# A streaming encoder layer on 8 cores: the key norms of the attention heads chained, four lags lengthened, and four kinds of copies moved from VectorE to ScalarE

## The chip, the cores and the metric

The program runs on all 8 cores of one Trainium2 chip. The prompt's 512 frames are cut over cores 0 to 6, core 7 does the 64 new frames of the running stream; each core owns 74 frames and also computes keys and values for a window of 512. The time is that of the slowest core, in device microseconds (us).

## The reference

One layer, with weights shared by prompt and sample (f32 throughout):

```python
h = rmsnorm(x) * (1 + scale(c)) + shift(c)
q, k, v, f, g_a, glu, g_b, m_a, m_b = split(h @ w_in)
q, k = rmsnorm(q), rmsnorm(k)                       # per head of 128
F = cumsum(log_sigmoid(f + b_f))
attn = softmax(q @ k.T / sqrt(128) + F_q - F_k, causal) @ v     # 8 heads
cv = silu(layernorm(depthwise_causal(glu_lin * sigmoid(glu_gate), width=31)))
merged = sigmoid(m_a) * ((attn * silu(g_a)) @ w_oa) + sigmoid(m_b) * ((cv * silu(g_b)) @ w_ob)
y = x + gate(c) * (merged @ w_out)
```

Keys, values, log forget values and the last 30 rows of the convolution are outputs too. The sample attends to 1024 cached rows besides its own.

## The kernel before

All weights come from HBM once, as a stream of 338 pieces of 128x1024 (512 KB), listed in `STREAM`, through a ring of 12 slots, `w_raw`, that SyncE (SP) fills in order. A slot is loaded again when the piece in it has been used. TensorE multiplies in three products that make up an f32 one: ScalarE rounds a piece to `w_hi` (L702), VectorE subtracts for `w_lo` (L875), and TensorE takes hi by hi, hi by lo and lo by hi. ScalarE and VectorE run some 7 pieces ahead of TensorE.

The stream in order: 64 pieces that make scale and shift, mixed with the weights of the first keys and values (span up to 161 us; their products also go on four strips of 32 columns of TensorE, L1232); then the gate logits (L1281); then the projections in chunks of 8 pieces (q, ga, gl, gg, gb, each twice), in which the later heads' key and value pieces and 32 pieces for `gate` (a running sum on VectorE, L888) are mixed; then the merge gates ma, mb; the products with w_oa, w_ob (pa, pb); and w_out. I call the part from 161 to 480 us the middle: the attention of all 8 heads runs there, between the pieces.

What is not a piece's own work is a stage. `make_plan` gives each stage a place n in the stream, per engine; an engine walks through n = 80, 81, ..., doing its stages of n and then its conversions. Within an engine the order is fixed, and a stage that waits holds up all behind it. The helper `follows(us, n)` gives the place by which TensorE has had that many us of planned work, `begins` the next one after them; the lags in the plan are such numbers.

A head t goes through: `k_square` (ScalarE, sq and sq_hi), `k_square_low` (VectorE, sq_lo), `k_sum` (TensorE, L1333), `k_root` (ScalarE), `k_inverse` twice and `k_norm` (VectorE, kn, L1083), `k_join` (adds cached keys `past_k`, L1089), `scores` (TensorE, L1352 to L1355), `score_max` (VectorE), `exp` (ScalarE, probs), `turn_probs` (TensorE transposes, L1362), then the copies of the turned probabilities from PSUM to `p_t`: 444 columns on ScalarE (L829), 148 and 74 on VectorE (L1114, L1115), `values` (TensorE, L1371), `attend` (VectorE). `v_tok` turns values and adds cached ones (`past_v`). `past_k` and `past_v` of head t+1 are loaded after the scores and values of head t. The key chain of head t+1 starts one place after the scores of head t. GpSimd does the depthwise convolution in two halves (L680, L686), about 276 to 356 and 406 to 480 us.

Of the kernel before, what the change touches and what calls it, by code (L numbers as in the profile page):

```python
# [25 lines left out]
F32 = mybir.dt.float32  # L26
# [62 lines left out]
F_ROWS = 2 * H  # L89
# [6 lines left out]
def make_plan():  # L96
# [92 lines left out]
    for name, c in [u[1:3] for u in stream if u[0] == "chunk" and u[3] == 0]:  # L189
        n = where["chunk", name, c, PIECES - 1]  # L190
        if name == "q":
# [8 lines left out]
            at("dve", n + 1, "q_cols", c)  # L200
# [5 lines left out]
        if name == "gg":  # L206
# [4 lines left out]
            at("dve", n + 1, "conv_in", c)  # L211
            if c:
                at("sp", n + 3, "store_conv", c)
# [10 lines left out]
    start, b, d = first + 1, bias, first  # L224
# [10 lines left out]
    for t in range(H):  # L235
        start = max(start, kept.get((t, 0), first))
        at("act", start, "k_square", t)
        at("dve", start, "select", t)
        n = begins(0.6, start - 1)
        at("dve", n, "k_square_low", t)  # L240
        n = follows(2.4, n)
        pe(n, 0.5, "k_sum", t)
        at("act", n + 1, "k_root", t)
        n = begins(2, n)
        at("dve", n, "k_inverse", t, 0)
        n = begins(1, n)
# [8 lines left out]
        b = max(follows(3, n), queries[t // HC], bias, follows(2, d + 1))  # L255
# [45 lines left out]
    for j in range(KT // HC):  # L301
        n = where[(("pb", 1, 1), ("pa", 2, 1), ("pb", 2, 1), ("pa", 3, 1))[j]]
        pe(n, 0.9, "gate_sum", j)
        at("dve", n + 1, "gate_row", j)
# [46 lines left out]
def build(nc, a, o):  # L351
    ctx = ExitStack()
    with ctx:
# [95 lines left out]
        pick = sb("pick", [P, 2])  # L449
        kv_at = room(4 * HEADS0 * 2 * WIN)  # L450
# [14 lines left out]
        f_rows = place("f_rows", [F_ROWS, WIN], pr_at)  # L465
# [4 lines left out]
        wf = place("wf", [P, KT, F_ROWS], pt_at + 4 * KT * H, F32R)  # L470
        v_tok = sb("v_tok", [P, ST, P])
        kn_at = room(8 * WIN)
        assert pt_at + 4 * KT * (H + F_ROWS) <= kn_at + 8 * WIN
# [26 lines left out]
        wf_hi_ready, wf_ready, f_done, qgs_ready = sem("wf_hi_ready"), sem("wf_ready"), sem("f_done"), sem("qgs_ready")  # L500
# [144 lines left out]
        def _(pool):  # L645
# [4 lines left out]
            pool.memset(c_pad[:], 0.0).then_inc(padded, 1)  # L650
            pool.memset(pick[:], 0.0).then_inc(padded, 1)
# [43 lines left out]
        def _(act):  # L695
# [23 lines left out]
            act.activation(wf[:, :, 0:H], wf_in[:], ACT.Copy).then_inc(wf_hi_ready, 1)  # L719
# [28 lines left out]
            def stage(what, *arg):  # L748
# [16 lines left out]
                if what == "q_root":  # L765

                    c, = arg
                    act.wait_ge(q_summed, c + 1)
                    act.activation(q_sum[:], q_sum[:], ACT.Sqrt, scale=1.0 / P, bias=eps_c[0:OWN]).then_inc(q_rooted, 1)
                if what == "sigmoid":  # L770
# [53 lines left out]
                if what == "probs_first":  # L824
# [767 lines left out]
```

## Time and profile before

| | before |
|---|---|
| median of 3 runs | 674.96 us (672.0 to 676.22) |
| the profiled execution | 668.0 us |
| its slowest core (1): first to last instruction | 666.3 us |
| spans of cores 0 to 7 | 657.4, 666.3, 653.1, 660.1, 663.5, 658.6, 655.2, 662.8 us |
| TensorE busy, core 1 | 601.9 us (90%) |
| VectorE busy | 494.1 us (74%) |
| ScalarE busy | 374.4 us (56%) |
| GpSimd busy | 157.5 us (24%) |
| moved from and to HBM | 192.53 MB, mean 289 GB/s |
| w_lo (L875), VectorE | 242 x 1301 ns |
| w_hi (L702), ScalarE | 242 x 1049 ns |

PE is TensorE, DVE VectorE, ACT ScalarE, POOL GpSimd. A product's span in the profile is longer than the step to the next one, as they are pipelined: six of 512 columns take 1.40 us. "Idle before, releaser" names what ended an engine's idle time. The granted clock is given as a share of 2.4 GHz.

### The profile page before, as it was taken

The page shows a single profiled execution, that of the slowest core. Times are in us where ns is not written, and L with a number is a line of the kernel's source. Part 1 is how long each engine was busy: PE and PEld are TensorE (multiplying, and loading weights), DVE is VectorE, ACT ScalarE, POOL GpSimd, SP SyncE. Part 2 cuts the span into 40 slices and gives each one's busy share as a digit, 9 for nine tenths or more (in the row PEclk, how much of TensorE's full clock was granted, in tenths as well). Part 3 has the DMA queues.
Part 4 walks back from the last instruction along what each step waited for, and adds up shares of the span by engine and source line. Part 5 has one row for each costly group of instructions (what it writes and reads, how often), then busy time and mean ns, then how long its engine had stood idle before and what let it go on. Part 6 is the DMA issues. An engine that isn't in the chain of part 4 may idle for free. (4 is left out here: it accounts for less than half of the span.)

```text
span 666.3 us, 8451 instructions; the slowest of 8 cores (653.1 to 666.3 us)
## 1 busy us (share of the span) xinstructions
PE 601.9 (90%) x3114; PEld 402.7 (60%) x3114; DVE 494.1 (74%) x535; ACT 374.4 (56%) x443; POOL 157.5 (24%) x146
## 2 busy tenths in 40 slices
PE   6479998999998998989779899699999999799987
PEld 4136666766676776666457576566666556456554
DVE  2633333337499877789986798878889798999896
ACT  4433333337747548274370766456678987576673
POOL 2000000000000000399993006999700000200000
PEclk9669999999999999999798999899999999999999
DMA  8999999999799999699685999566999999999994
GB/s 228 305 335 307 337 330 325 330 332 319 226 288 292 283 298 312 202 312 307 200 272 141 308 292 294 220 206 215 277 330 327 324 333 335 306 338 332 324 354 161
DMA packets 56937, 192.53 MB, mean 289 GB/s; under 512 B 9966, under 2 KB 10350, under 8 KB 56383
## 3 DMA queue, kind: packets, MB, share of 16 engines
q1 hardware_dynamic: 56896, 191.99, 90.5%
q8 instruction: 25, 0.41, 0.2%
q14 instruction: 16, 0.13, 0.1%
HBM read 190.62 MB, written 1.34 MB: 288 GB/s over the span
## 5 line engine op out<-in xcount | busy, mean ns | idle before, releaser
L875 DVE TENSOR_TENSOR w_lo<-w_raw,w_hi 128x1024 fp32r<-128x1024 f32 (+1 forms) x242 | 308.0, 1301 | 100.3 <-ACT w_hi L702 99.3
L702 ACT ACTIVATE w_hi<-w_raw 128x1024 fp32r<-128x1024 f32 (+1 forms) x242 | 248.5, 1049 | 166.6 <-DMA w_raw<-in_w 103.2
L680 POOL TENSOR_TENSOR taps<-ext,conv_w 128x296 f32<-128x296 f32 x62 | 71.3, 1151 | 326.2 <-DVE ext L1050 321.7
L1434 PE MATMUL ps<-w_hi,h_hi 128*74 128x512 f32 (+1 forms) x288 | 115.0, 399 | 1.6 <-DVE w_lo L875 1.6
L1434 PE MATMUL ps<-w_hi,h_lo 128*74 128x512 f32 (+1 forms) x288 | 113.3, 393 | 0.0
L1434 PE MATMUL ps<-w_lo,h_hi 128*74 128x512 f32 (+1 forms) x288 | 113.0, 393 | 0.0
L686 POOL TENSOR_TENSOR acc<-taps,acc 128x296 f32<-128x296 f32 x58 | 75.2, 1297 | 0.0
L1434 PEld LDWEIGHTS ps<-w_hi,h_hi 128*74 128x74 f32 (+1 forms) x288 | 42.9, 149 | 25.6 <-DVE w_lo L875 3.9
L1415 PE MATMUL ps<-h_hi,w_hi 128*128 128x512 f32 x144 | 57.1, 397 | 0.0
L1434 PEld LDWEIGHTS ps<-w_lo,h_hi 128*74 128x74 f32 (+1 forms) x288 | 42.7, 148 | 23.6
L1415 PE MATMUL ps<-h_hi,w_lo 128*128 128x512 f32 x144 | 56.2, 391 | 0.0
L1415 PE MATMUL ps<-h_lo,w_hi 128*128 128x512 f32 x144 | 56.1, 389 | 0.0
L1434 PEld LDWEIGHTS ps<-w_hi,h_lo 128*74 128x74 f32 (+1 forms) x288 | 42.8, 149 | 20.6
L1232 PE MATMUL ps<-w_raw,c_pad 128*32 128x256 f32 x512 | 38.8, 427 | 12.1 <-DMA w_raw<-in_w 10.7
L1261 PE MATMUL ps<-h_hi,w_hi 128*128 128x512 f32 x112 | 46.5, 416 | 0.0
L1261 PE MATMUL ps<-h_lo,w_hi 128*128 128x512 f32 x112 | 44.5, 397 | 0.0
L1261 PE MATMUL ps<-h_hi,w_lo 128*128 128x512 f32 x112 | 44.5, 397 | 0.0
L888 DVE SCALAR_TENSOR_TENSOR gate_acc<-w_raw,c_silu,gate_acc 128x1024 f32<-128x1024 f32 x30 | 43.5, 1450 | 0.0
L735 ACT ACTIVATE x_t<-x_t,shift_s,scale_c 128x448 f32<-128x448 f32 x16 | 12.2, 759 | 43.5 <-DVE scale_c L932 43.5
L1232 PEld LDWEIGHTS ps<-w_raw,c_pad 128*32 128x32 f32 x512 | 14.4, 117 | 35.1 <-DMA w_raw<-in_w 21.3
L1415 PEld LDWEIGHTS ps<-h_hi,w_hi 128*128 128x128 f32 x144 | 27.0, 188 | 6.1 <-issue 0.3
L1415 PEld LDWEIGHTS ps<-h_hi,w_lo 128*128 128x128 f32 x144 | 27.0, 188 | 5.8
(197 smaller groups left out, 787.4 us busy)
## 6 DMA issues: line engine op xcount, KB each, us to landing
w_raw<-in_w SPq DMA_DIRECT2D x322, 512.0 KB, 9.4
w_raw<-in_w_kv SPq DMA_DIRECT2D x16, 448.0 KB, 11.4
past_v<-in_past_v SPq DMA_DIRECT2D x8, 576.0 KB, 7.8
x_t<-in_x SPq DMA_DIRECT2D x4, 1024.0 KB, 11.9
past_k<-in_past_k SPq DMA_DIRECT2D x8, 512.0 KB, 8.2
x_own<-in_x_own SPq DMA_DIRECT2D x4, 128.0 KB
out_y<-y_out SPq DMA_DIRECT2D x4, 128.0 KB
ext<-in_state SPq DMA_DIRECT2D x1, 416.0 KB, 11.0
```

The costliest lines, as they stand in the source:

```text
L680: pool.tensor_tensor(taps[:, w % 2], ext[:, four, w:w + OWN], conv_w[:, four, w:w + 1].broadcast_to([P, HC, OWN]), ALU.mult).then_inc(conv ...
L686: pool.tensor_tensor(acc[:] if w < W else cv[:, four], taps[:, (w - 1) % 2], acc[:] if w > 1 else conv_w[:, four, W:W + 1].broadcast_to([P ...
L702: act.activation(w_hi[:, s % PARTS, 0:w], w_raw[:, n % RING, 0:w], ACT.Copy).then_inc(hi_ready, 1)
L735: act.activation(x_t[:, k, slots], x_t[:, k, slots], ACT.Identity, scale=scale_c[:, k:k + 1], bias=shift[:, k:k + 1]).then_inc(h_ready, 1)
L875: dve.tensor_tensor(w_lo[:, n % RING, 0:w], w_raw[:, n % RING, 0:w], w_hi[:, s % PARTS, 0:w].bitcast(F32), ALU.subtract).then_inc(lo_ready, 1)
L888: ins = dve.scalar_tensor_tensor(out=dst, in0=w_raw[:, n % RING], scalar=c_silu[:, k:k + 1], in1=dst, op0=ALU.mult, op1=ALU.add)
L1232: mm = pe.matmul(ps[TC * j:TC * (j + 1), B_SS, 0:2 * P], c_pad[:, CK * q + kk], w_raw[:, n % RING, 2 * P * j:2 * P * (j + 1)], start=(q == ...
L1261: mm = pe.matmul(ps[:, j], w[:, P * j:P * (j + 1)], x[:, k], start=(k == 0 and m == 0), stop=(k == KT - 1 and m == 2))
L1415: mm = pe.matmul(ps[:, B_KV], w[:, P * kk:P * (kk + 1)], x[:, k], start=(k == 0 and m == 0), stop=(k == KT - 1 and m == 2))
L1434: mm = pe.matmul(ps[0:WIN - first, chunk_bank(name, c)], x[:, k, first:WIN], w[:, CW * kk:CW * (kk + 1)], start=(k == 0 and m == 0), stop= ...
```

## The change

Five parts, all in one diff:

1. The copies of the turned probabilities are all three on ScalarE (`turned_probs`); VectorE keeps the reciprocal of the sums (`probs_inverse`), which no longer waits for the transposes.
2. The query columns (`q_cols`), the convolution's last input rows (`conv_tail`) and the four gate rows (`gate_row`) are copied by ScalarE.
3. The key chain of head t+1 is started one place after the norm of head t (`squares`), and no longer after its scores; only `k_norm` itself keeps its place behind them.
4. Lags: sum of squares 2.4 to 7 (for t > 0), squares' low part 0.6 to 2.5, inverse 2 to 3.5, scores 3 to 6, transposed probabilities 4 to 6, values 4 to 8.
5. The gate logits: `wf` is plain f32, padded to 32 columns with zeros (a memset on GpSimd); four tiles of the contraction go side by side on four strips of columns, and `pick_f` (from `ident`) adds the strips up when the logits are turned.

```diff
-    start, b, d = first + 1, bias, first
+    start, squares, b, d = first + 1, first + 1, bias, first
     for t in range(H):
-        start = max(start, kept.get((t, 0), first))
-        at("act", start, "k_square", t)
+        n = max(squares, kept.get((t, 0), first))
+        at("act", n, "k_square", t)
         at("dve", start, "select", t)
-        n = begins(0.6, start - 1)
+        n = begins(2.5 if t else 0.6, n - 1)
         at("dve", n, "k_square_low", t)
-        n = follows(2.4, n)
+        n = follows(7 if t else 2.4, n)
         pe(n, 0.5, "k_sum", t)
         at("act", n + 1, "k_root", t)
-        n = begins(2, n)
+        n = begins(3.5 if t else 2, n)
         at("dve", n, "k_inverse", t, 0)
-        n = begins(1, n)
+        n = begins(1.5, n)
         at("dve", n, "k_inverse", t, 1)
-        n = begins(1, n)
+        n = max(begins(1, n), start)
         at("dve", n, "k_norm", t)
+        squares = n + 1
...
-        b = max(follows(3, n), queries[t // HC], bias, follows(2, d + 1))
+        b = max(follows(6 if t else 3, n), queries[t // HC], bias, follows(2, d + 1))
...
-        n = max(follows(4, e), n + 1)
+        n = max(follows(6, e), n + 1)
         pe(n, 0.6, "turn_probs", t)
-        at("act", n + 1, "probs_first", t)
-        at("dve", n + 1, "probs_second", t)
-        d = max(follows(4, n + 1), gated[t // HC])
+        at("act", n + 1, "turned_probs", t)
+        at("dve", n + 1, "probs_inverse", t)
+        d = max(follows(8, n + 1), gated[t // HC])
...
+            pool.memset(wf[:], 0.0).then_inc(wf_zeroed, 1)
...
+                if what == "q_cols":
+                    c, = arg
+                    act.wait_ge(turned, turn_done("q", c))
+                    act.activation(qn[:, HC * c:HC * (c + 1)].rearrange("p h q -> p (h q)"), ps[:, B_TURN, 0:HC * OWN], ACT.Identity, scale=q_gs[:]).then_inc(qn_ready, 1)
...
+                if what == "conv_tail":
+                    act.wait_ge(u_ready, c + 1)
+                    act.activation(tail[:, HC * c:HC * (c + 1)], ext[:, HC * c:HC * (c + 1), EXT - PADW:EXT], ACT.Copy).then_inc(tail_ready, 1)
...
+                    full = KEY_T - 7
                     act.activation(p_t[:, 0:6].rearrange("p j q -> p (j q)"), ps[:, B_SC, 0:6 * OWN], ACT.Copy).then_inc(pt_ready, 1)
+                    act.activation(p_t[:, 6:6 + full].rearrange("p j q -> p (j q)"), ps[:, B_SC + 1, 0:full * OWN], ACT.Copy).then_inc(pt_ready, 1)
+                    act.activation(p_t[0:LAST_T, KEY_T - 1], ps[0:LAST_T, B_SC + 1, full * OWN:(full + 1) * OWN], ACT.Copy).then_inc(pt_ready, 1)
...
+                if what == "gate_row":
+                    act.wait_ge(gate_summed, c + 1)
+                    act.activation(gate_row[:, CW * c:CW * (c + 1)], ps[0:OWN, B_F + c % 2], ACT.Copy).then_inc(gate_ready, 1)
...
-            for k in range(KT):
+            strips = P // TC
+            for k0 in range(0, KT, strips):
                 for m, x in enumerate((h_hi, h_lo)):
-                    mm = pe.matmul(ps[0:F_ROWS, B_SS], wf[:, k], x[:, k], start=(k == 0 and m == 0), stop=(k == KT - 1 and m == 1))
+                    for j in range(strips):
+                        mm = pe.matmul(ps[TC * j:TC * (j + 1), B_SS], wf[:, k0 + j], x[:, k0 + j].bitcast(F32),
+                                       start=(k0 == 0 and m == 0), stop=(k0 == KT - strips and m == 1))
```

The removed stages of VectorE are the same copies, as `tensor_copy` or `tensor_scalar`.

How this moves instructions. First VectorE around the values of head 2, before: the copies to p_t, the inverse, norm and attention of heads 3 and 2 in turn.

```order
L1109 RECIPROCAL stat_inv<-stat_sum 74x1
L1114 COPY p_t<-ps 128x148
L1115 COPY p_t<-ps 64x74
L1076 RECIPROCAL sq<-sq 128x256
L875 TENSOR_TENSOR w_lo<-w_raw,w_hi 128x1024
L888 SCALAR_TENSOR_TENSOR gate_acc<-w_raw,c_silu,gate_acc 128x1024
L1015 RECIPROCAL q_sum<-q_sum 74x4
L1016 TENSOR_TENSOR nat<-ps,q_sum 74x512
L1076 RECIPROCAL sq<-sq 128x256
L875 TENSOR_TENSOR w_lo<-w_raw,w_hi 128x1024 x2
L1083 SCALAR_TENSOR_TENSOR kn<-kv_raw,qk_g,sq 128x512
L1123 SCALAR_TENSOR_TENSOR y_a<-ps,stat_inv,y_a 74x128
```

And in the changed kernel (L898 is w_lo, L911 the gate sum, L1096 k_norm, L1102 k_join, L1082 sq_lo, L1122 the reciprocal, L1130 attend):

```order
L1096 SCALAR_TENSOR_TENSOR kn<-kv_raw,qk_g,sq 128x512
L898 TENSOR_TENSOR w_lo<-w_raw,w_hi 128x1024
L1122 RECIPROCAL stat_inv<-stat_sum 74x1
L911 SCALAR_TENSOR_TENSOR gate_acc<-w_raw,c_silu,gate_acc 128x1024
L1102 TENSOR_TENSOR kn<-kn,past_k 128x448
L898 TENSOR_TENSOR w_lo<-w_raw,w_hi 128x1024 x2
L1082 TENSOR_TENSOR sq_lo<-sq,sq_hi 128x512
L898 TENSOR_TENSOR w_lo<-w_raw,w_hi 128x1024
L911 SCALAR_TENSOR_TENSOR gate_acc<-w_raw,c_silu,gate_acc 128x1024
L898 TENSOR_TENSOR w_lo<-w_raw,w_hi 128x1024
L1031 TENSOR_REDUCE q_sum<-z_sig 74x4
L1130 SCALAR_TENSOR_TENSOR y_a<-ps,stat_inv,y_a 74x128
```

The norm and the join of head 3 now stand around head 2's reciprocal, and the low squares of head 4 ahead of the attention of head 2; no copy to p_t is left.

Then ScalarE at the same place, before (L829 the one copy to p_t, L810 and L811 the squares of the next head's keys):

```order
L764 ACTIVATE z_sig<-ps 74x512
L702 ACTIVATE w_hi<-w_raw 128x1024 x2
L799 ACTIVATE kv_raw<-ps 128x512
L829 ACTIVATE p_t<-ps 128x444
L702 ACTIVATE w_hi<-w_raw 128x1024
L769 ACTIVATE q_sum<-q_sum,eps_c 74x4
L702 ACTIVATE w_hi<-w_raw 128x1024 x7
L810 ACTIVATE sq<-kv_raw 128x512
L811 ACTIVATE sq_hi<-kv_raw 128x512
```

In the changed kernel (L846 to L848 the copies, L826 and L827 the squares, L706 w_hi):

```order
L838 ACT_TABLE_LOAD
L838 ACTIVATE probs,stat_sum<-ps,stat_neg 74x1088
L706 ACTIVATE w_hi<-w_raw 128x1024 x3
L846 ACTIVATE p_t<-ps 128x444
L847 ACTIVATE p_t<-ps 128x148
L848 ACTIVATE p_t<-ps 64x74
L826 ACTIVATE sq<-kv_raw 128x512
L827 ACTIVATE sq_hi<-kv_raw 128x512
L706 ACTIVATE w_hi<-w_raw 128x1024 x2
L769 ACTIVATE z_sig<-ps 74x512
L706 ACTIVATE w_hi<-w_raw 128x1024 x2
```

The squares of head 4 stand right behind the copies of head 2, where they stood behind eight conversions.

Last, TensorE at the gate logits: before, 32 products of 16 columns, the first four of them:

```order
L1281 MATMUL ps<-h_hi,wf 16x512
L1281 MATMUL ps<-h_lo,wf 16x512
L1281 MATMUL ps<-h_hi,wf 16x512
L1281 MATMUL ps<-h_lo,wf 16x512
L1281 MATMUL ps<-h_hi,wf 16x512
```

and in the changed kernel all eight sets of four:

```order
L1286 MATMUL ps<-h_hi,wf 32x512 x4
L1286 MATMUL ps<-h_lo,wf 32x512 x4
L1286 MATMUL ps<-h_hi,wf 32x512 x4
L1286 MATMUL ps<-h_lo,wf 32x512 x4
L1286 MATMUL ps<-h_hi,wf 32x512 x4
L1286 MATMUL ps<-h_lo,wf 32x512 x4
L1286 MATMUL ps<-h_hi,wf 32x512 x4
L1286 MATMUL ps<-h_lo,wf 32x512 x4
```

Thirty-two instructions stay thirty-two, but each set of four writes four different strips.

## Rows read from the trace of the kernel before

**Rows 1.** Windows of core 1 by stage; columns as in the first line of rows 2.

```profile
161.00:276.00 115.00, 110.45 (x535) 77.83 (x534) 91.78 (x104) 68.50 (x79) 0.00 (x0) 1.00 0.90 275
276.00:356.00 80.00, 68.25 (x314) 48.64 (x312) 69.19 (x65) 40.50 (x47) 76.30 (x62) 0.94 0.80 250
356.00:406.00 50.00, 46.74 (x225) 34.16 (x224) 39.36 (x44) 26.19 (x30) 0.69 (x2) 1.00 0.95 282
406.00:480.00 74.00, 67.71 (x327) 47.81 (x326) 62.13 (x56) 44.35 (x50) 71.58 (x61) 0.98 0.74 239
480.00:662.00 182.00, 174.01 (x771) 105.41 (x769) 161.29 (x158) 132.26 (x143) 5.12 (x2) 1.00 0.97 320
```

**Rows 2.** Windows of core 1 and then of core 2, and both spans.

```profile
core 1: us, PE busy (x) PEld busy (x) DVE busy (x) ACT busy (x) POOL busy (x), PEclk, DMA share, GB/s
...
161.00:480.00 319.00, 293.15 (x1395) 208.44 (x1394) 262.48 (x264) 179.54 (x205) 148.58 (x124) 0.98 0.85 261
...
161.00:480.00 319.00, 305.56 (x1473) 217.57 (x1472) 275.79 (x280) 192.34 (x221) 162.60 (x124) 0.99 0.87 276
...
core 1: 666.3 us, clock 0.970
core 2: 653.1 us, clock 0.966
```

**Rows 3.** Who waited for whom, 161 to 480 us: us in total, times, longest.

```profile
DVE w_lo L875 <- ACT w_hi L702: 40.2, 21, 7.1
...
PE ps L1371 <- DVE p_t L1115: 12.6, 4, 5.1
...
PE ps L1333 <- DVE sq_lo L1069: 8.6, 4, 3.3
...
PE ps L1352 <- issue: 4.6, 1, 4.6
```

**Rows 4.** Timeline at one stall of the value products: start, length, engine, instruction.

```profile
341.91 0.53 ACT L829 ACTIVATE p_t<-ps 128x444 f32<-128x444 f32 x1
...
349.69 0.29 DVE L1114 COPY p_t<-ps 128x148 f32<-128x148 f32 x1
349.90 0.22 DVE L1115 COPY p_t<-ps 64x74 f32<-64x74 f32 x1
...
350.17 1.81 PE L1371 MATMUL ps<-v_tok,p_t 128*74 128x128 f32 x8 [4.07 <-DVE p_t L1115]
```

**Rows 5.** Timeline at the stall of the scores.

```profile
320.17 1.23 DVE L1089 TENSOR_TENSOR kn<-kn,past_k 128x448 f32<-128x448 f32 x1
...
321.50 1.16 PE L1352 MATMUL ps<-g_rows,sel 128*74 128x512 f32 x3 [4.58 <-issue]
```

**Rows 6.** Chain of work: value products behind a stall and without one.

```profile
350.17 3.96 PE ps L1371 x18
...
389.48 2.11 PE ps L1371 x18
```

**Rows 7.** Gate logits, conditioning strips, a full f32 product, a ScalarE copy.

```profile
L1281 PE MATMUL ps<-h_hi,wf x16: 388/392/397, 161.6 to 168.5; 128*16 128x512 f32 x16
...
L1232 PE MATMUL ps<-w_raw,c_pad 128*32 128x256 f32 x512 | 38.8, 427 | 12.1 <-DMA w_raw<-in_w 10.7 <-DVE scale_c L932 1.1
...
L789 ACT ACTIVATE gb_t<-ps 128x296 f32<-128x296 f32 x2 | 0.8, 420 | 4.8 <-PE ps L1308 4.8
...
584.98 0.86 PE ps L1390 x2
```

**Rows 8.** Chain of work: a projection piece and a key piece.

```profile
376.46 1.40 PE ps L1434 x6
377.86 5.45 PE ps L1415 x24
```

**Rows 9.** DMA issues: KB each, median us to landing.

```profile
past_v<-in_past_v SPq DMA_DIRECT2D x8, 576.0 KB, 7.8
...
past_k<-in_past_k SPq DMA_DIRECT2D x8, 512.0 KB, 8.2
```

More of the change, by code:

```diff
@@ L211, in make_plan @@
             at("dve", n + 1, "conv_in", c)
+            at("act", n + 2, "conv_tail", c)
             if c:
@@ L303, in make_plan @@
         pe(n, 0.9, "gate_sum", j)
-        at("dve", n + 1, "gate_row", j)
+        at("act", n + 1, "gate_row", j)
         n = where["pb", j, H // CK - 1]
@@ L449, in build @@
         pick = sb("pick", [P, 2])
+        pick_f = sb("pick_f", [P, H])
         kv_at = room(4 * HEADS0 * 2 * WIN)
@@ L823, in stage @@
                                    bias=stat_neg[0:OWN], accum_out=stat_sum[0:OWN]).then_inc(exp_done, 1)
-                if what == "probs_first":
+                if what == "turned_probs":
                     t, = arg
@@ L949, in _ @@
                     dve.tensor_scalar(q_gs[:], qk_g[:, 0:1], SCALE, None, ALU.mult).then_inc(qgs_ready, 1)
-                    dve.wait_ge(wf_hi_ready, 1)
-                    dve.tensor_tensor(wf[:, :, H:2 * H], wf_in[:], wf[:, :, 0:H].bitcast(F32), ALU.subtract).then_inc(wf_ready, 1)
+                    dve.wait_ge(masks_ready, 4)
+                    dve.tensor_reduce(pick_f[:], ident[:].rearrange("p (j h) -> p h j", j=P // TC)[:, 0:H], AX.X, ALU.add).then_inc(picked, 1)
                     dve.wait_ge(g_hi_ready, 1)
@@ L1019, in stage @@
                     dve.sem_inc(chunk_read, 1)
-                if what == "q_cols":
-                    c, = arg
-                    dve.wait_ge(turned, turn_done("q", c))
-                    if c == 0:
-                        dve.wait_ge(qgs_ready, 1)
-                    dve.tensor_scalar(qn[:, HC * c:HC * (c + 1)].rearrange("p h q -> p (h q)"), ps[:, B_TURN, 0:HC * OWN], q_gs[:], None, ALU.mult).then_inc(qn_ready, 1)
-                    dve.wait_ge(qn_ready, c + 1)
-                    dve.sem_inc(turn_read, 1)
                 if what == "attn_gate":
@@ L1103, in stage @@
                                       ALU.add).then_inc(turn_read, 1)
-                if what == "probs_second":
+                if what == "probs_inverse":
                     t, = arg
@@ L1109, in stage @@
                     dve.reciprocal(stat_inv[0:OWN], stat_sum[0:OWN]).then_inc(inv_ready, 1)
-                    dve.wait_ge(tr_done, t + 1)
-                    if t:
-                        dve.wait_ge(av_done, t)
-                    full = KEY_T - 7
-                    dve.tensor_copy(p_t[:, 6:6 + full].rearrange("p j q -> p (j q)"), ps[:, B_SC + 1, 0:full * OWN]).then_inc(pt_ready, 1)
-                    dve.tensor_copy(p_t[0:LAST_T, KEY_T - 1], ps[0:LAST_T, B_SC + 1, full * OWN:(full + 1) * OWN]).then_inc(pt_ready, 1)
                 if what == "attend":
@@ L1292, in turn @@
                     pe.wait_ge(v0_kept, 2)
+                    pe.wait_ge(picked, 1)
                     for st in range(ST):
-                        for m in range(2):
-                            mm = pe.matmul(ps[:, B_TURN, H * st:H * (st + 1)], f_rows[:, P * st:P * (st + 1)], ident[0:F_ROWS, H * m:H * (m + 1)], start=(m == 0), stop=(m == 1))
+                        mm = pe.matmul(ps[:, B_TURN, H * st:H * (st + 1)], f_rows[:, P * st:P * (st + 1)], pick_f[:], start=True, stop=True)
                 elif what == "v":
```

27 lines of the change are left out of this document (14 added, 13 removed).

## The prediction

> **What bounds the kernel now.** I read the windows by stage first, for what each engine does in each. From 161 us (the first keys done) to 480 us (attention done) TensorE is busy in all but 25.8 us, while the DMA is idle for 10%, 20%, 5% and 26% of the four stretches and VectorE for 11 to 23 us in each; after 480 us the DMA share is 0.97 [rows 1]. So the DMA sets the pace at the end and TensorE in the middle: a ring slot is loaded again only when TensorE has read it. Over all cores, core 1 has 293.15 us of TensorE in those 319 us and core 2 has 305.56, so 12.4 us more idle, and core 1 ends 13.2 us later (666.3 against 653.1) [rows 2]. Idle time of TensorE in the middle thus reaches the end one for one; that is my main evidence.
>
> The table of waits names this idle: 12.6 us in front of the value products for `p_t` of L1115 (4 times), 8.6 us in front of the key sums for `sq_lo` (4), 4.6 us in front of one set of scores [rows 3], together all of the 25.8. For the why I read the timeline around one stall. ScalarE had its part of `p_t` at 342.4; VectorE's two copies began at 349.7, and TensorE sat 4.07 us until 350.17 [rows 4]. VectorE was not waiting for those scores, it had other work ahead in its queue. The scores stall is the same: `kn` was joined from 320.17 on, while TensorE had been free since 321.50 - 4.58 = 316.9 [rows 5]. And after such a stall the work itself is slow: the values took 3.96 us behind the stall at 350 and 2.11 us at 389 [rows 6], with a mean granted clock of 0.94 in 276 to 356 us against 1.00 around it [rows 1].
>
> **The change part by part.**
>
> *The turned probabilities on ScalarE.* Three copies in a row there: 0.53 us measured; the other two read 148 and 74 columns, and VectorE takes 0.29 and 0.22 for them [rows 4]. On ScalarE 296 columns take 0.42 and 444 take 0.53 [rows 4, 7], so 0.30 and 0.24 along that slope; bounds 0.22 and 0.53. `p_t` would have stood complete at 341.91 + 1.07 = 343.0, where TensorE wanted it at 346.1. All 12.6 us go, also before the added lag (8 us of TensorE work instead of 4) counts.
>
> The Trainium skill (TensorEngine Tiling, PSUM Bottleneck) says to use both ScalarE and VectorE for emptying PSUM, which speaks against this part. By it each of the 8 heads would lose 0.54 us, 4.3 us in all and 658 for my forecast; here the row of the second engine shows the division as what came last, since that engine's queue was 7.8 us behind.
>
> *More lag and the chain head on head.* The sum of squares of keys is asked for 7 us of TensorE work behind `sq_lo`, not 2.4; the longest stall there is 3.3 [rows 3], so 8.6 goes. The norm of head t+1 is begun behind the norm of head t and the scores follow its join by 6 us, not 3. The one stall of 4.6 is 1.6 us longer than the 3 us added, but the join also no longer stands behind head t's whole softmax; I take it as gone.
>
> *The clock.* Two value products behind a stall cost 3.96 - 2.11 = 1.85 each (the other is at 428 us), the scores, with somewhat more work in them, an estimated 2.3: 6.0 us. No stall, no loss.
>
> *The gate logits.* Before, the 16 products of h_hi start from 161.6 to 168.5, each with one of h_lo behind it: 6.9 / 15 x 16 = 7.4 us [rows 7]. Now 8 sets of four column strips in plain f32. A set's price: a full product of f32, 128x512, takes 0.86 [rows 7], so 6.9 in all if the four strips run together. They did in the rows of the conditioning: 512 records, 38.8 us, 64 pieces, so 0.61 a piece for four strips of 256 columns [rows 7]; doubled for 512 columns that is 1.2 a set and 9.7 in all as an upper bound. One behind the other it would be 32 x 0.86 = 27.5. I take 6.9, nearest to what the pieces show once the overlap of their ends is left out. The turn of the logits drops from 8 products to 4; 1 us. Together 1.3 us, on TensorE's path. The zeroing of `wf` on GpSimd and the sum that makes `pick_f` lie in the first 30 us, where TensorE waits for other things; about 0.5 us if that cover were gone.
>
> *VectorE's relief.* It loses 8 x 0.51 (`p_t`), two query copies, two tails and four gate rows, some 9 us of work, 6 of them before 480. ScalarE takes them; it is busy 40 of 80 us in the stretch where it is tightest for VectorE [rows 1]. They cost nothing as long as that slack covers them, and 9 us or less without it.
>
> *What gets later or tighter.* (a) ScalarE's key squares now stand right behind VectorE's norm of the head before, so ScalarE waits for VectorE seven times, with weight conversions of the stream queued behind it. VectorE converts the low parts of what ScalarE already did meanwhile, so I take 0.3 us each, 2 in all. (b) Heads come every 14 pieces of the stream instead of about 17. The next cached keys are asked for after one head's scores and needed at the join 7 pieces later, where there were 12 to 14: four pieces of 1.4 and one of 5.45 [rows 8], 11 us, against a landing of 8.2 (cached values: 7.8, with about 8 us) [rows 9]. VectorE would wait there, 0 to 3 us a head; I take 3 in all, as it trails TensorE by some us itself. (c) In 276 to 356 us GpSimd's convolution makes VectorE slower: 69.19 us for 65 instructions, against 39.36 for 44 behind it; it has only 10.8 us idle there [rows 1]. TensorE's 11.75 of idle and 4.2 of clock loss there can't all be won: 4 back, plus half a head of work that moves into this stretch. (d) Small new waits for `w_lo`, as VectorE's lead shrinks when TensorE no longer pauses: 3.
>
> Sum on core 1: 25.8 + 6.0 + 1.3 = 33.1 won, 2 + 3 + 4 + 3 = 12 given back, 21 left. The span of 666.3 becomes 645.3; with the 1.7 us around it 647.0 for the profiled execution's 668.0. The median of the runs shown is 7.0 above that execution, so **654**. Core 2 has less to win but also less to end from: 653.1 less its 13.4 of idle, about 4 of clock and 1.3 is 634, as core 1's ceiling (666.3 - 33.1 = 633). The slowest core should be any of them.
>
> **The rivals.**
> - *VectorE and the DMA fill the gap.* TensorE's idle in the two convolution stretches (11.75 and 6.3 [rows 1]) comes back as waits for `w_lo`, with its clock loss of 6.0; only 33.1 - 24 = 9 us are won: 666. For it: VectorE is busy 86% and 84% there. Against it: part of its own idle is time in which it waited for ScalarE, which waited for slots that TensorE held (40.2 us in the middle [rows 3]).
> - *Everything is won.* No give-back: 642. Against it: the DMA share would pass 0.95 in the middle, and a transfer is never ahead of its slot.
> - *ScalarE blocks (slower).* If (a) is wrong and the wait for VectorE's norm delays the weight conversion by as much as VectorE trails, 4.6 us at the join at 321 [rows 5], TensorE idles that long seven times, 32 us, each with 1.85 of clock loss, 13: against the 33 won that is +12, 687. It decides once the block is longer than the lead with which low parts stand ready for TensorE. Against it: ScalarE is idle for 39.5 of the 80 us in which VectorE trails most [rows 1].
> - *The strips don't run together.* +20.6 on the 654: 675, no change.
>
> **How the numbers follow.** My case 0.52, with a range of its own from 643 to 665; VectorE and DMA fill the gap 0.22; all won 0.11; ScalarE blocks 0.11; strips one by one 0.04. The range of 642 to 670 leaves out the slower case and the outer parts of the others, about 2 in 10. What can be told from no change is about 1% (6.7 us). Faster by more than that: 0.52 + 0.11 + half of the 0.22 and a little over, 0.75; within 1%: the rest of that case and the strips, 0.14; slower 0.11.
>
> **What would show it.** Right: no wait of TensorE for `p_t` and next to none for `sq_lo`; TensorE's clock at 1.00 from 276 to 356 us; eight sets of logits in about 7 us (wrong: 27); DMA share near 0.9 or more in the middle; the first merge-gate piece 15 to 25 us earlier. The small waits of (b) show as VectorE idle in front of the join and of `v_tok`. The first rival shows as TensorE waiting for `w_lo` between 270 and 480; the slower one as ScalarE idle in front of the key squares and VectorE idle for `w_hi` behind it. The prediction is wrong if another wait of over 10 us in all stands in front of TensorE in the middle.

## The result, and the profile after

The changed kernel takes 663.37 us (median of 4 runs, 662.91 to 665.92) where the kernel before takes 673.48; the ratio is 0.9856, 95% interval 0.9806 to 0.9905. That is 10 us faster, where 20 were predicted (654). The time lies inside the range of 642 to 670, but half of the expected gain is missing.

The windows of core 1 by stage, in the changed kernel (columns: us, busy time of PE, its weight loads, DVE, ACT and POOL with counts, granted clock, DMA share, GB/s), and the middle of cores 1 and 2:

```profile
161.00:276.00 115.00, 112.65 (x570) 77.87 (x568) 91.24 (x100) 71.58 (x89) 0.00 (x0) 0.99 0.92 278
276.00:356.00 80.00, 71.88 (x343) 52.13 (x342) 76.38 (x66) 44.85 (x59) 71.89 (x56) 0.94 0.85 266
356.00:406.00 50.00, 49.08 (x242) 37.16 (x241) 44.54 (x43) 25.48 (x31) 12.48 (x10) 1.00 0.93 284
406.00:480.00 74.00, 74.00 (x356) 50.46 (x356) 68.91 (x54) 54.91 (x65) 72.04 (x51) 1.00 0.93 290
480.00:660.00 180.00, 161.23 (x694) 96.92 (x691) 148.38 (x139) 118.62 (x131) 13.73 (x11) 0.97 0.91 297
...
161.00:480.00 319.00, 307.62 (x1504) 217.62 (x1503) 281.07 (x261) 196.82 (x242) 156.41 (x115) 0.98 0.90 279
...
161.00:480.00 319.00, 308.16 (x1516) 217.42 (x1516) 279.38 (x260) 196.68 (x242) 156.70 (x115) 0.98 0.92 280
```

Against [rows 1] the middle is what was hoped for: TensorE idles 11.4 us from 161 to 480 us, not 25.8, and the stretch from 406 to 480, which had 6.3 of it, has none. The DMA share rose from 0.85 to 0.90. The last window is one that the prediction did not look at for new waits: TensorE was busy in all but 8 of 182 us there before, and is now idle in 18.8 of 180, with the DMA share down from 0.97 to 0.91. Core 2, which was ahead by 12.4 us of TensorE work [rows 2], now has the same busy time as core 1.

The waits of core 1, first of 161 to 480 us and then of 476 to 506 (engine and line, who it waited for: us in total, times, longest):

```profile
DVE w_lo L898 <- ACT w_hi L706: 28.0, 22, 3.3
...
PE ps L1308 <- DVEq L1066: 4.4, 1, 4.4
...
PE ps L1357 <- DVE y_a L1130: 3.5, 2, 2.6
...
PE ps L1357 <- DVE g_rows L1025: 2.3, 1, 2.3
...
PE ps L1338 <- DVE sq_lo L1082: 1.1, 1, 1.1
```

```profile
DVE ch_sum L1140 <- POOL cv L690: 6.9, 1, 6.9
...
PE ps L1317 <- DVE ch_sum L1140: 6.6, 1, 6.6
```

Beside [rows 3]: no wait for `p_t`, 1.1 us for `sq_lo` in place of 8.6. In their stead stand three smaller ones, for `attend` (L1130), for the bank that the turn of the values shares with the turn of the convolution's input (L1066), and for the bias rows; and behind 480 us one that no row of before had. The channel sum (L1140), the first stage of the layer norm over the convolution's result, needs GpSimd's convolution. VectorE stands before it with all low parts of the stream queued behind, and TensorE stands before the product that uses the sum: 6.6 us on core 1, 5.7 to 8.2 us over the cores, on every one.

In the kernel before, the last instruction of the convolution and the channel sum on core 1 were 17.6 us apart (start, length):

```profile
478.56 1.62 POOL L686 TENSOR_TENSOR cv<-taps,acc 128x296 f32<-128x296 f32 x1
...
497.76 1.25 DVE L1133 TENSOR_REDUCE ch_sum<-cv 128x74 f32<-128x592 f32 x1
```

The page of the changed kernel's slowest core (6), busy times and the chain that ended last (each step followed back to what released it), and below it the chain of the kernel before:

```profile
PE 600.2 (91%) x3138; PEld 400.6 (61%) x3138; DVE 497.4 (75%) x511; ACT 376.2 (57%) x466; POOL 174.0 (26%) x147
...
PE 32%; DMA 26%; DVE 17%; POOL 13%; ACT 5%; issue 5%; SPq 2%; POOLq 0%; DVEq 0%; ACTq 0%
```

```profile
PE 33%; DVE 6%; DMA 5%; ACT 2%; issue 2%; ACTq 0%; DVEq 0%
```

GpSimd stands in the chain of the changed kernel with 13%, and in that of before not at all (whose shares add up to 48%, so it reaches back over the last half of the span, in which the second half of the convolution lies). It is busy for 26% of the span, and that is enough: its convolution is one chain with a fixed start (after `conv_in` of the second half, piece 190 of the stream) and a fixed place where it is needed (the channel sum, between pieces 231 and 233).

So I took the start of each piece's first product from the traces, as a mean over the eight cores, for this and for the later runs. The second column is what lies ahead of the second half's input, the third where it runs, the fourth where its result was asked for. Not all of a difference is time won: with the change (and the lags) one set of value products (2.1 us) moved from the third column to the fourth, and the turn of the values, the key sum, the turn of the probabilities and the value products of one more head moved from the third to the second (3.6 us by the figures in the kernel's plan, an estimate).

| kernel, us (mean of 8 cores) | 80 to 190 | 190 to 231 | 231 to 240 | 240 to end | sum | 2nd half of the convolution |
|---|---|---|---|---|---|---|
| before | 228.2 | 92.8 | 13.2 | 156.6 | 490.8 | 398.8 to 477.2 (78.3) |
| changed | 228.5 | 79.0 | 24.5 | 157.0 | 489.0 | 403.0 to 488.3 (85.3) |
| copies alone | 226.8 | 87.3 | 13.2 | 157.9 | 485.2 | 399.6 to 484.8 (85.2) |
| lags alone | 229.6 | 79.3 | 24.6 | 156.8 | 490.4 | 403.9 to 490.1 (86.2) |
| changed, sum 8 pieces later | 229.1 | 79.0 | 15.2 | 158.8 | 482.1 | 404.2 to 494.6 (90.4) |
| changed, turn moved | 222.9 | 81.6 | 23.1 | 156.9 | 484.5 | 399.3 to 485.1 (85.8) |
| changed, both moved | 222.4 | 81.1 | 15.2 | 159.5 | 478.3 | 397.9 to 490.2 (92.3) |

TensorE came to piece 231 at 489.8 us in the kernel before, 12.6 us after the convolution's end; it now comes at 477.6, 10.7 us before it. From 190 to 231 TensorE takes 13.8 us less, of which some 5.7 are moved work; the next nine pieces take 11.3 more, of which 2.1 are moved work.

The convolution's own end moved the other way by 11.1 us. It starts 4.2 us later: 1.6 because TensorE comes to piece 190 later, and 2.6 because VectorE does `conv_in` 3.8 us behind that piece's start and no longer 1.2. And it takes 7.0 us longer. So nearly the whole lead of 12.6 us went to the convolution itself: from 190 to 231 TensorE now needs 79.0 us and GpSimd's half 85.3, where it was 92.8 and 78.3.

A caution on this table: the profiled execution of the kernel before was a quick one, so the sums of two rows can't be subtracted for the gain. Over the 15 executions of it in the first group of runs below, the mean core's span is 666.3 us and the slowest's 672.2; its traced execution has 659.6 and 666.3. For the changed kernel (four executions) the two are 658.7 and 662.2. The mean core thus won 7.6 us, and the slowest 10, as the cores now end within 6.8 us of each other where it was 13.0.

In the third group of runs below, 13 of the 18 executions of the kernel before had a granted clock of 0.93 or less on some cores (671 to 698 us) and are left out; the five that remain average 662.4 us, some 12 less than in the first and the last group, so the four kernels of that group are compared with one another only.

### The profile page after: what moved, and what is told of

The parts are those of the page before. It is cut to its first block, busy times and chain, and to the rows that moved or that the text cites. A ratio compares the mean times of both kernels' runs of the same rounds, so it can differ in the third digit from the quotient of the medians.

```text
span 661.5 us, 8495 instructions; the slowest of 8 cores (655.2 to 661.5 us)
## 1 busy us (share of the span) xinstructions
PE 600.2 (91%) x3138; PEld 400.6 (61%) x3138; DVE 497.4 (75%) x511; ACT 376.2 (57%) x466; POOL 174.0 (26%) x147
## 4 chain that ended last, share of the span: by engine, by line
PE 32%; DMA 26%; DVE 17%; POOL 13%; ACT 5%; issue 5%; SPq 2%; POOLq 0%; DVEq 0%; ACTq 0%
DMA w_raw<-in_w 23%; PE ps L1439 11%; DVE w_lo L898 8%; POOL acc L690 7%; POOL taps L684 6%; PE ps L1264 6%; PE ps L1420 5%; ACT w_hi L706 3%; DMA x_t<-in_x 3%; PE ps L1456 2%; DVE gate_acc L911 2%; DVE sq L1089 2%; PE ps L1469 2%; PE ps L1235 1%; PE ps L1360 1%
## 5 line engine op out<-in xcount | busy, mean ns | idle before, releaser
L898 DVE TENSOR_TENSOR w_lo<-w_raw,w_hi 128x1024 fp32r<-128x1024 f32 (+1 forms) x242 | 315.4, 1332 | 92.5 <-ACT w_hi L706 91.2
L706 ACT ACTIVATE w_hi<-w_raw 128x1024 fp32r<-128x1024 f32 (+1 forms) x242 | 246.9, 1047 | 133.0 <-DMA w_raw<-in_w 90.0
L684 POOL TENSOR_TENSOR taps<-ext,conv_w 128x296 f32<-128x296 f32 x62 | 75.1, 1212 | 318.8 <-DVE ext L1064 314.3
L690 POOL TENSOR_TENSOR acc<-taps,acc 128x296 f32<-128x296 f32 x58 | 88.6, 1527 | 0.0
L1235 PE MATMUL ps<-w_raw,c_pad 128*32 128x256 f32 x512 | 39.2, 427 | 13.6 <-DMA w_raw<-in_w 12.5
L911 DVE SCALAR_TENSOR_TENSOR gate_acc<-w_raw,c_silu,gate_acc 128x1024 f32<-128x1024 f32 x30 | 43.4, 1448 | 0.0
L740 ACT ACTIVATE x_t<-x_t,shift_s,scale_c 128x448 f32<-128x448 f32 x16 | 12.1, 754 | 43.2 <-DVE scale_c L955 43.2
## 6 DMA issues: line engine op xcount, KB each, us to landing
x_t<-in_x SPq DMA_DIRECT2D x4, 1024.0 KB, 12.6
```

The source lines that it names most:

```text
L684: pool.tensor_tensor(taps[:, w % 2], ext[:, four, w:w + OWN], conv_w[:, four, w:w + 1].broadcast_to([P, HC, OWN]), ALU.mult).then_inc(conv ...
L690: pool.tensor_tensor(acc[:] if w < W else cv[:, four], taps[:, (w - 1) % 2], acc[:] if w > 1 else conv_w[:, four, W:W + 1].broadcast_to([P ...
L706: act.activation(w_hi[:, s % PARTS, 0:w], w_raw[:, n % RING, 0:w], ACT.Copy).then_inc(hi_ready, 1)
L898: dve.tensor_tensor(w_lo[:, n % RING, 0:w], w_raw[:, n % RING, 0:w], w_hi[:, s % PARTS, 0:w].bitcast(F32), ALU.subtract).then_inc(lo_ready, 1)
L911: ins = dve.scalar_tensor_tensor(out=dst, in0=w_raw[:, n % RING], scalar=c_silu[:, k:k + 1], in1=dst, op0=ALU.mult, op1=ALU.add)
L1235: mm = pe.matmul(ps[TC * j:TC * (j + 1), B_SS, 0:2 * P], c_pad[:, CK * q + kk], w_raw[:, n % RING, 2 * P * j:2 * P * (j + 1)], start=(q == ...
```

## The experiments

**The channel sum later.** The changed kernel with eight stages, from the channel sum to `conv_low`, planned from a place 8 pieces later:

```diff
-    n = where["chunk", "ma", 1, 5]
+    n = where["chunk", "mb", 1, 5]
     at("dve", n, "channel_tiles", 0)
...
```

> The changed kernel with the eight stages of the layer norm over channels (first channel sum to conv_low) put 8 pieces of the stream later. In the profile of the changed kernel TensorE stands 6.6 us at the first channel sum on core 1, because the convolution on GpSimd ends at 489.4 us while the stream has reached that place at 480. Theory G (GpSimd's convolution is the new bound): the wait goes, with the slower matmuls behind it; 231 to 240 of the stream takes about 14 us again in place of 24, and the time falls by 6 to 10 us from the changed kernel's 663, to 653 to 657 (ratio to the kernel before 0.970 to 0.976). Rival D (the end is set by the DMA of the weights, and the wait only hides in it): no more than 2 us, 661 to 663.

656.32 us, ratio 0.9742 (0.9724 to 0.9761), against 0.9856 for the change. Piece 231 to 240 takes 15.2 us (13.2 and the value product), the wait of TensorE is gone. 7 us come back from one number, so it was no DMA bound that hid behind the wait. In all, this kernel wins 17 of the 20 us that were predicted for the change.

The same edit in the kernel before:

> The same move of the eight stages alone, in the kernel before. There the convolution ends at 480.2 us on core 1 and the stream reaches the first channel sum at 498. Theory G: no wait stands there, so no change, 0.998 to 1.002. If the move itself brought anything (less VectorE work in that stretch, for instance), the ratio would fall below 0.995 and the first run's gain would not be the wait's alone.

674.42 against 673.89, 1.0005 (0.9983 to 1.0027). The move is worth nothing where the convolution is done in time. (This trace is of an execution nearer the median, 671.4 us: 93.5 us from 190 to 231, the convolution's half 79.0 and done 12.1 us ahead.)

**A shorter convolution, nothing moved.** The changed kernel with 24 of the 31 taps (seven are left out of the result; the waits that count taps are changed with it):

```diff
+WT = 24
-                for w in range(W + 1):
-                    if w < W:
+                for w in range(WT + 1):
+                    if w < WT:
...
```

> The changed kernel with 24 of the 31 taps of the convolution; 7 taps are left out of the result, nothing else is moved, and the channel sum stands where the change has it. Each half on GpSimd should take 85 x 24/31 = 66 us, so that the second ends near 470, ahead of the stream (477.6 on the mean core). Theory G (the duration of GpSimd's second half sets when the stream passes that place): no wait at the first channel sum, 231 to 240 of the stream back from 24.5 to 15, the time 653 to 657. Rival M (moving the eight stages won its 7 us because VectorE had less to do there, not by the wait): here those stages haven't moved, so 661 to 663.

0.9778 (0.9756 to 0.9800). The second half took 67.9 us and ended at 466.8, ahead of the stream; 231 to 240 took 15.4. No stage was moved here, so what counts at that place is when GpSimd is done, and not what VectorE has to do there. The ratio is above the 0.9742 of the first run, but the two are from different chips; by the working under the turn of the values, ratios of this group stand some 0.005 higher than those of the first.

**The parts alone.** The copies on ScalarE in the kernel before (two more activations there, two copies less on VectorE), and the planner's numbers alone:

> The kernel before with one part of the change alone: all three copies of the turned probabilities on ScalarE, with the old lags. By the prediction's step the 12.6 us of waits for p_t go, and 3.7 us of slow products behind them; without a new bound that is 16 us on core 1 and 656. Theory G: the part of it won after conv_in of the second half (404 us) is not limited by the convolution as long as the stream reaches the first channel sum after 480 us, so most of it should stay: 660 to 664, ratio 0.980 to 0.986. Rival: the wait moves to the other stages of the same head (attend, sq_lo), then under 5 us, above 668.

> The kernel before with the planner's numbers of the change alone (norm behind norm, key sums 7 us, scores 6 us, turned probabilities 6 us, values 8 us behind), and all copies on the engines of before. By the prediction the longer lag alone (8 us of TensorE work in place of 4 behind the turn) also covers p_t in most heads; sq_lo's 8.6 us go as well. Theory G: 662 to 666, with a wait at the first channel sum of 3 to 8 us. If copies and lags must both be there for a gain, above 669.

Copies 0.9839 (0.9809 to 0.9869), lags 0.9905 (0.9892 to 0.9919). The copies alone bring as much as the whole change. The lags alone carry the stream to piece 231 exactly as the change does (79.3 us from 190), and lose it at the same place. The waits of core 1, copies first:

```profile
PE ps L1330 <- DVE sq_lo L1072: 10.7, 4, 5.0
```

```profile
PE ps L1313 <- DVE ch_sum L1134: 7.9, 1, 7.9
...
PE ps L1353 <- DVE y_a L1124: 4.2, 3, 2.1
...
PE ps L1304 <- DVEq L1053: 3.0, 1, 3.0
```

The copies remove the wait for `p_t` and leave the one for `sq_lo`; the lags remove the first and most of the second (2.0 us). With the copies alone the stream reaches piece 231 at 485.1, where the convolution ends at 484.8, so the lead is used up with no wait yet; what is won beyond that between pieces 190 and 231 is lost at the channel sum. The lags with the late sum:

> The kernel before with the longer lags and the norm chain, all copies on their old engines, and the late channel sum of the first run. Lags alone gave 0.9905 with a wait of up to 9.1 us at the channel sum. Theory G: about 7 us come back here too, 659 to 662, ratio 0.978 to 0.983. The rest to the first run's 0.9742 is then what the copies on ScalarE are worth beside the longer lags: 3 to 5 us by the difference 0.9905 to 0.9856, although the stream's places agree to 1.5 us in both profiles. If the copies are worth nothing beside the lags, 656 to 658.

0.9807 (0.9790 to 0.9823): 0.0098 better than the lags alone on another chip, near the 0.0114 of the first run. The 0.0065 from there to 0.9742 would be what the rest of the change (copies and logits) is worth beside the lags, but 0.9742 is from another chip, and the traces don't show it: 80 to 190, 190 to 231 and 231 to 240 take 229.5, 79.2 and 15.2 us here, and 229.1, 79.0 and 15.2 in the changed kernel with the late sum. By that, the copies and the logits are worth next to nothing once the lags are there.

**The gate logits alone.**

> The kernel before with the gate logits alone in four column strips of plain f32 and their turn in 4 products. The prediction took 0.5 us from the logits and 0.8 from the turn: 1.3 less, ratio 0.998. The profile of the changed kernel has 8 sets at 0.86, 7.0 us for 7.3 before, so 0.999 to 1.001 is as likely. If it costs anything (zeroing wf on GpSimd, the later start of the logits in the changed kernel's profile, 163.4 against 161.1), the ratio is 1.002 to 1.004 and the stream's first piece behind it starts 1 to 2 us later.

0.9987 (0.9971 to 1.0004), 0.9 us less by the ratio: the interval takes in no change, so nothing is shown. In the changed kernel the sets of four strips start about as predicted, 0.86 to 0.88 us apart:

```profile
163.50 1.06 PE L1286 MATMUL ps<-h_hi,wf 128*32 128x512 f32 x8
164.38 1.04 PE L1286 MATMUL ps<-h_lo,wf 128*32 128x512 f32 x8
...
170.50 0.46 PE L1439 MATMUL ps<-w_hi,h_hi 128*74 128x512 f32 x1
```

**The turn of the values.** The 4.4 us wait at L1308 has `conv_in` in front: both turns use one bank, and the plan had put one right behind the other.

```diff
         n = max(begins(0, b), kept.get((t, 1), first), begins(5, d))
+        if ("turn", "u", 0) in stages["pe"].get(n - 1, []) or ("turn", "u", 1) in stages["pe"].get(n - 1, []):
+            n += 3
         pe(n, 0.5, "turn", "v", t)
```

> The kernel of the first run (late channel sum) with one more move: where the turn of a head's values stands right behind the turn of the convolution's input, it goes 3 pieces later. In the profile TensorE stands 4.3 us there, since both turns share one bank and VectorE reads the first late; 134 to 150 of the stream takes 36.7 us against 32.1 before the change. If TensorE's idle time there reaches the end, 3 to 5 us less: 652 to 654. If it is only moved (the convolution's first half is not late, but heads 2 to 5 now come 7 pieces later), or if DMA takes it up, 656 to 658.

0.9727 (0.9712 to 0.9743), the late sum included, against 0.9742 on another chip: not told apart by the ratios. On its own chip, though, this kernel stands 5.1 us below the lags with the late sum (649.3 against 654.4, means), and the last group below measures 5.1 us for this move by itself. Both fit if the copies and logits bring nothing beside the lags and the first run's kernel would have stood near 0.980 on this chip. That it would is worked out, not run; it does say that ratios from different groups can't be compared to better than some 0.005.

**The third group, on one chip.**

> The kernel before with all copies of the turned probabilities on ScalarE (0.9839 alone) and the late channel sum. In the profile of the copies alone the second half of the convolution ends at 484.8 us on the mean core and the stream is at the channel sum at 485.1, so it is just not limited by it. Theory G: the late sum brings nothing here on most cores, 0.980 to 0.985. If the late sum brings 6 us here as well, its worth isn't the wait's: 0.973 to 0.976.

> The changed kernel with the late channel sum (0.9742) and the query columns, the convolution's inputs and the gate rows copied by VectorE again, as before the change. The prediction held them for free (VectorE's relief of some 5 us, no path). By that 0.973 to 0.976. If VectorE's relief counts, as it is busy 77 of 80 us beside the convolution, the ratio rises by the 2 to 3 us of work in the middle: 0.977 to 0.980. If ScalarE's waits behind VectorE (tail <- ext, longest 4.7 us) cost, it falls: 0.970 to 0.973.

> The changed kernel with the turn of the values put 3 pieces behind the turn of the convolution's input, and the channel sum where the change has it. It takes away a stall of 4.3 us of TensorE at 278 us. Theory G: what is won between the two starts of the convolution and its end is lost at the channel sum, so 0.983 to 0.988, as the changed kernel (0.9856), with the wait there longer by 2 to 6 us. If idle time of TensorE reached the end one for one, as the prediction had it, 0.978 to 0.980.

> The turn moved as there, and the first channel sum 13 pieces later than in the change rather than 8. With 8 (0.9727) the second half of the convolution ended at 486.5 us on the mean core and TensorE never stood for the channel sum in the profile. Theory G: nothing more to win, 0.971 to 0.975. If some cores still wait for the convolution there (in the late sum's profile it ended at 494.6), 1 to 2 us less, 0.969 to 0.971; if the branch now comes too late for the second merge product, more than 0.976.

Means: copies with the late sum 654.4, everything but the query columns, tails and gate rows 650.6, the turn moved alone 657.6 (from 654.0 to 661.9, so of little use), both moves 645.6. The ratios read 0.9904 (0.9868 to 0.9940), 0.9847 (0.9818 to 0.9875), 0.9928 (0.9872 to 0.9984) and 0.9773 (0.9738 to 0.9808), and can't be set beside those of the other groups. What stands is the order: both moves 5.0 us ahead of the next, and the copies alone 3.8 behind the kernel with the lags, now that the channel sum stands late in both. (Both moves put the channel sum 12 pieces later, from piece 231 to 243, and not 13.)

What the times of this group can't say, its traces do in part. For the copies with the late sum, the rival was that the move brings its 6 us here too, where nothing waits. 190 to 231 takes 86.7 us and 231 to 240 takes 13.0, against 87.3 and 13.2 without the move, and in neither trace does TensorE wait for the channel sum: nothing is gained at that place, as expected. The ratio, 0.9904 where 0.980 to 0.985 was expected, decides nothing. For VectorE's relief of the small copies, the three stretches up to piece 240 take 229.1, 79.0 and 15.2 us with the copies back on VectorE, and the same three numbers in the first run: no gain up to piece 240.

**Time won ahead of the second half's input, on one chip.** The question left was whether time won before the second half's input is passed on. The kernels are the changed one, the one with the turn moved, and the one with both moves.

> The changed kernel once more, to stand beside the next two on one chip: 0.981 to 0.990, with a wait of 6 to 9 us at the first channel sum on every core.

> The changed kernel with the turn of the values put 3 pieces later at both turns of the convolution's input, channel sum as in the change; beside the changed kernel on one chip. This takes 4 us of idle time away BEFORE the convolution's second half can start (its input is turned at piece 190). If what is won ahead of that start is passed on, since the second half then starts and ends earlier (394 to 480 us in the profile taken before, against 403 to 488 in the changed kernel's on another chip), it is 3 to 6 us faster than the changed kernel. If the channel sum takes it up too, 0 to 1 us.

> Both moves: the turn 3 pieces later and the channel sum 13 pieces later. Beside the changed kernel on one chip: 12 to 16 us faster than it, of which 3 to 6 are the turn's and 7 to 10 the channel sum's; ratio to the kernel before 0.962 to 0.971.

| | median us | ratio | 95% interval |
|---|---|---|---|
| before | 673.43 | | |
| changed | 664.12 | 0.9856 | 0.9823 to 0.9889 |
| turn moved | 659.02 | 0.9779 | 0.9745 to 0.9813 |
| both moved | 651.98 | 0.9679 | 0.9642 to 0.9716 |

The turn's 4.4 us of wait bring 5.1 us, with the channel sum where it was. It lies ahead of piece 190, so the second half of the convolution begins and ends earlier (399.3 to 485.1 against 403.1 to 488.3 in this group's own profile of the changed kernel), and the stream's 190 to 231 isn't what counts: that stretch even grew by 2.6 us, as a set of value products (2.1 us) moved into it, and was absorbed. My expectation of the same kernel in the third group (no gain, as the channel sum takes it) was wrong for that reason. Then the late sum brings 7.0 more. Both moved is the fastest version here, 21 us below the kernel before. Its middle and its end on core 1:

```profile
161.00:480.00 319.00, 310.80 (x1529) 219.24 (x1527) 280.99 (x264) 198.60 (x244) 166.80 (x117) 0.98 0.93 282
...
480.00:640.00 160.00, 148.01 (x644) 88.70 (x644) 142.33 (x132) 117.55 (x129) 15.83 (x9) 1.00 0.99 325
```

From 480 us on the DMA share is 0.99, and TensorE's 12 us of idle time there stand against a DMA that is busy throughout; what is left to win is 8.2 us of TensorE's idle time in the middle.

## Why the prediction came out at twice the gain, step by step

- *"Idle time of TensorE in the middle thus reaches the end one for one; that is my main evidence."* This is the step that failed. It was true from core to core of the kernel before (a line through the eight cores rises by 1.06 us of span per us of idle time), where the convolution ended 12.6 us ahead of the stream on the mean core and no core had to wait for it. Cores of one kernel compared with each other don't show what a change runs into. That lead was the ceiling of what could be won between pieces 190 and 231, and 11.1 us of it went to the convolution's own later start and longer run. So the sum of 33.1 won and 12 given back lacks a term: the wait at the channel sum, 6.6 us on core 1 and up to 8.2, with a lower clock around it. I had GpSimd's end (480 us) and the place of the channel sum (498 us, core 1) in the trace and did not set one against the other. With the channel sum out of the way (first run) or the convolution shorter (24 taps) most of the missing time is back.
- *The size of the idle time.* I summed on core 1, at the far end: its 25.8 us stand against a mean of 18.3 over the cores in the same execution. After the change it is 11.3. So 7 us of idle went from the mean core, where the sum took all 25.8 of core 1. That is the second mis-sized term, of about the same size as the first.
- *The turned probabilities.* The wait for `p_t` is gone in both kernels with the copies. Predicted were 12.6 and 3.7 of clock; alone they measure 10.9 us (673.9 to 663.0, means). Right as a mechanism, smaller in size: the wait was 12.6 us on core 1 but 8.8 to 12.6 over the cores, 10.4 on the mean one. The two small copies take 0.29 and 0.22 us on ScalarE, where 0.30 and 0.24 were estimated. The kernel with the lags alone has no wait for `p_t` either: each of the two parts covers it.
- *More lag.* `sq_lo` 8.6 to 1.1: right. What the sum lacked is that the denser order makes waits of its own: 4.4 for the turn of the values behind `conv_in`, 3.5 of scores for `attend`, 2.3 for the bias rows, 10.2 in all. The 12 us that I gave back were for other waits. The prediction's sign of being wrong, another wait of over 10 us in the middle, thus came only as a sum of three, and the wait that cost most stands behind 480 us, where no sign was set.
- *The clock.* Wrong. It stays at 0.94 in 276 to 356 us on core 1, now around the 4.4 us wait. And the new wait costs one of its own: 0.86 from 479 to 504 us on core 1, with a DMA share of 0.77, where the rows around the old place of the channel sum, in the kernel before, have 1.00 and 1.01:

```profile
498.00:511.00 13.00, 13.00 (x65) 8.35 (x64) 11.61 (x12) 10.52 (x13) 0.00 (x0) 1.00 1.01 329
...
479.00:504.00 25.00, 18.45 (x89) 12.16 (x88) 16.52 (x17) 11.51 (x14) 9.99 (x11) 0.86 0.77 242
```

- *The gate logits.* 8 sets in 7.0 us, 6.9 said; alone 0.9 us, not told from none, where 1.3 was said (its two parts, 7.4 - 6.9 and 1, make 1.5).
- *(a) ScalarE behind the norm.* In front of the squares it waits 3.8 us for `kn` in all, off the path: the slower rival (ScalarE blocks) is refuted. *(b) Late caches:* on the slowest core they land in 8.2 and 7.4 us, and neither TensorE nor VectorE waits for a cached tile. 3 us too many.
- *VectorE and the DMA fill the gap (rival, 666).* Nearest in its number, but not its mechanism: TensorE has no wait for `w_lo` between 161 and 480 us on core 1. What filled the gap is the wait for GpSimd, whose work VectorE shares a port with, as the last section argues.
- *First merge-gate piece 15 to 25 us earlier.* 460.3 to 446.7 on core 1, 13.6; on the mean core 7.3.

## What to carry to other kernels

When waits are taken away from a stream, look for each chain that runs beside it on another engine, with a fixed start and a fixed place where it is needed, and write down its lead (the time from its end to the place that needs it). That lead is the ceiling of the gain behind its start, however low its engine's busy share is, and it shrinks by whatever makes the chain itself start later or run longer: here by 11.1 of 12.6 us. Time won ahead of the start of such a chain passes on; time won while it runs does not, once the lead is used up. And sum over the mean core beside the slowest: the core that happens to be last in one execution overstates the idle time that can be won.

## What the hardware showed that I had not expected

The same GpSimd instruction takes twice as long while VectorE converts weights. Two engines on the timeline of core 1 of the changed kernel, ahead of VectorE's wait (start, length):

```profile
465.57 7.59 POOL L690 TENSOR_TENSOR acc<-taps,acc 128x296 f32<-128x296 f32 x1
465.58 6.89 DVE L898 TENSOR_TENSOR w_lo<-w_raw,w_hi 128x1024 fp32r<-128x1024 f32 x6
...
474.37 8.23 DVE L898 TENSOR_TENSOR w_lo<-w_raw,w_hi 128x1024 fp32r<-128x1024 f32 x5 [1.82 <-ACT w_hi L706]
```

The timeline of GpSimd alone, there and in VectorE's wait:

```profile
474.79 1.56 POOL L684 TENSOR_TENSOR taps<-ext,conv_w 128x296 f32<-128x296 f32 x1
476.31 1.80 POOL L690 TENSOR_TENSOR acc<-taps,acc 128x296 f32<-128x296 f32 x1
478.19 1.56 POOL L684 TENSOR_TENSOR taps<-ext,conv_w 128x296 f32<-128x296 f32 x1
...
486.16 0.81 POOL L690 TENSOR_TENSOR acc<-taps,acc 128x296 f32<-128x296 f32 x1
487.04 0.69 POOL L684 TENSOR_TENSOR taps<-ext,conv_w 128x296 f32<-128x296 f32 x1
```

While VectorE waits, a multiply and an add take 0.69 and 0.81 us; beside low parts 1.56 and 1.80, and the low parts 1.65 each (five in 8.23) where six in a row took 1.15 (6.89). One add stood for 7.59 us behind those six. In the whole convolution the median add went from 1.02 us before (first line) to 1.80 after, the longest from 2.5 to 7.6:

```profile
L686 POOL TENSOR_TENSOR acc<-taps,acc x58: 802/1018/2508, 279.4 to 476.6; 128x296 f32<-128x296 f32 x58
...
L690 POOL TENSOR_TENSOR acc<-taps,acc x58: 805/1795/7592, 284.7 to 487.7; 128x296 f32<-128x296 f32 x58
```

The Trainium skill (SBUF — State Buffer, section SBUF: two separate sides) says that a VectorE operation with two inputs in SBUF and a GpSimd operation that reads SBUF exclude each other at a pair of ports that they share: whichever starts first holds it for its whole instruction, and the other is blocked. The row of 7.59 us agrees in that the add ended 0.69 us behind the sixth low part (473.16 against 472.47); that it began 0.01 us ahead of the first, no more than the rows resolve, and still got in between none of the six is what the rows add. By the rule alone a multiply, an add and two low parts would take 0.69 + 0.81 + 2 x 1.15 = 3.8 us; in the steady stretch such a round takes 3.4 (multiplies at 474.79 and 478.19), so they overlap a little.

So the convolution takes the longer, the fewer pauses the stream leaves VectorE. Undisturbed, a multiply and an add take 1.53 us (multiplies at 485.51 and 487.04), which would make 47 us for 31 of them, an estimate. The second half went from 78.3 us before to 85.3 in the changed kernel, which still gives it a rest of 7 us at its end, and to 90.4, 92.3 and 93.4 (changed kernel with the late sum, both moves, lags with the late sum) where VectorE no longer waits for it. Counted in the traces beside that half, on the mean core, VectorE does 0.35 low parts per us in the kernel before, 0.42 in the changed one and 0.47 to 0.48 in those three. A tap of the convolution takes 2.5, 2.75 and 2.9 to 3.0 us in them; with 24 taps it is 0.44 low parts and 2.8 us a tap. That VectorE's density is the cause follows from these rows; no run changed it alone.
